# Digits and expert numbers of a routed expert layer read from PSUM by VectorE

## The chip, the cores and the metric

The kernel runs on one core of a Trainium2 chip. Such a core has TensorE (PE, the matrix engine), VectorE (DVE), ScalarE (ACT), GpSimd (POOL), SyncE (SP, which here only issues transfers), a main on-chip memory (SBUF, 128 partitions) and a small accumulator memory of eight banks (PSUM, here `bank[0]` to `bank[7]`) into which TensorE writes. The metric is the device time of one execution in microseconds (us); lower is better.

## The reference

Two layers of a hybrid network run over 128 context tokens and 256 latent tokens of width 1024. In each layer a mixer (short convolution, attention, Fourier transform) is followed by an expert layer with 16384 experts (128 x 128), from which each token uses 16 per head, over 8 heads:

```python
q = (hf @ w_pq).reshape(T, PEER_HEADS, 2, PEER_KEY_DIM)
s = jnp.einsum('thpd,hpnd->thpn', q, sub_keys)
s1, i1 = lax.top_k(s[:, :, 0], PEER_TOPK)       # 16 best of 128 first keys
s2, i2 = lax.top_k(s[:, :, 1], PEER_TOPK)       # 16 best of 128 second keys
cand_s = s1[..., :, None] + s2[..., None, :]    # 16 x 16 pairs
cand_i = i1[..., :, None] * PEER_KEYS + i2[..., None, :]
top_s, pos = lax.top_k(cand_s, PEER_TOPK)       # 16 best pairs
e_idx = jnp.take_along_axis(cand_i, pos, axis=-1)
gate = jax.nn.softmax(top_s, axis=-1)
# then per token: a = gelu(u[e_idx] . x) * gate; out = sum a * v[e_idx]
```

The step in question is the one that turns `pos` into `e_idx`. A position is a pair of digits, a and b, each 0 to 15, and the expert is given by the numbers i1[a] and i2[b].

## The kernel before, in words

The weights come from HBM as panels of 128 x 1024 float32, four at a time in a ring (`raw`). A panel that needs full precision is used as the sum of two parts: ScalarE rounds it (`split_hi`, L404) and VectorE or GpSimd subtracts to get the rest (`split_lo`, L409). TensorE then does 24 matmuls for it: 16 with the high part (L562, L563) and 8 with the low part (L569), the last 8 waiting for `split_lo`. There are two buffers of each part, so a panel's parts can be made only once the panel two before it has been used.

After the mixer, a layer goes through these stages:

1. *Queries and first ranking.* TensorE computes the queries and the key scores, and VectorE takes the 16 best of 128 for each head, side and token block (L1578 to L1585). The results go to `vals` and `idxs` (L1592); `idxs` is bf16 in SBUF.
2. *Ranking of pairs, beside the first expert products.* TensorE works through 16 groups of four panels of `peer_u` (`scores_u`). ScalarE makes the high parts and applies gelu to the products (L1110), and GpSimd makes **all** low parts until group 11, since VectorE is ranking. VectorE runs `rank_experts` three times, once per block of 128 tokens, `t` = 0 for the context and 1, 2 for the latent tokens. It is a straight sequence: candidate sums (L1604), the 16 best (L1612 to L1617), the digits of their positions (L1625 to L1635), then the lookup. The lookup makes, for each of the two digits, a one-hot of 128 x 16 = 2048 elements by comparing the digit with 0..15 (`iota`, L1639), multiplies it by the numbers of the experts (L1644) and sums over 16 (L1647). Between, ScalarE computes the exponentials of the gates, at a fixed place in its own program (`top_exps`, behind every third group of panels), for which VectorE waits at L1649.
3. *Context rows.* From group 8 GpSimd gathers, between the splits, rows of `peer_u` and `peer_v` for the context tokens, 1 MB a row index (`gather`, L1260 and L1263); it waits for the first rank. From group 11 VectorE takes the rows (L1681 a dot product, L1675 an accumulation) and half of the low parts again, so its first L409 stands behind all three ranks.
4. *Gates for the latent tokens*, from the other two ranks (L1706 to L1744), then the closing products.

Nothing plans the order: each engine's program is written out by hand, and semaphores tie them. On VectorE `order.step` counts an instruction and, unless told otherwise, waits until it has completed before the next is issued; a loop's body must declare the number of its steps (`LAYER_STEPS`). Banks 0 and 1 take the expert products in stage 2; banks 4 to 7 serve the key scores before and some transposes after; banks 2 and 3 are not used from the last query panel of stage 1 until stage 4.

Of the kernel before, what the change touches and what calls it, by code (L numbers as in the profile page):

```python
# [35 lines left out]
P = 128  # L36
# [14 lines left out]
PH = 8  # L51
NK = 128
TOPK = 16
HK = PH * TOPK
# [72 lines left out]
def build(nc, panels, closing, mod_panels, rows, x_in, c_in, vecs, g_final, k_cache, v_cache, bias_in, mask_in, dft_in,  # L127
# [19 lines left out]
    iota, o = place("iota", o, P)  # L147
# [79 lines left out]
    idxs, o = place("idxs", o, TT * 2 * PH * TOPK, BF16)  # L227
# [13 lines left out]
    bank = [nc.alloc_psum_tensor(f"bank{i}", [P, 512], F32) for i in range(8)]  # L241
# [118 lines left out]
    def col(t, n, width=T):  # L360
        return t[:, n * width:(n + 1) * width]
# [928 lines left out]
    def _(dve):  # L1290
        V = nc.vector
        order = Order()
# [82 lines left out]
            dve.wait_ge(mod_loaded[s % 2], (n + 1) * 16)  # L1375
            modulation(V, col(mod_raw, s % 2, D), col(waste, s % 2, D), block, mod_used[s % 2])

        LAYER_STEPS = 344
        with dve.Fori(0, DEPTH) as l:
            layer = order.enter(l, 0, LAYER_STEPS)  # L1380
            add_bias(l, SHIFT1 * KT, 2 * KT)
# [211 lines left out]
                order.leave(inner, COUNT["pq"], steps)  # L1593


            def rank_experts(t, i1, i2, gate):
                width = 2 * PH * TOPK
                vt = vals[:, bass.ds(t * width, width)].rearrange("p (h c r) -> p h c r", h=PH, c=2)
                it = idxs[:, bass.ds(t * width, width)].rearrange("p (h c r) -> p h c r", h=PH, c=2)
                grid = [P, PH, TOPK, TOPK]  # L1600
                sums_of = cand[:, :].rearrange("p (h n) -> p h n", h=PH)
                for (c0, c1), (a0, a1), nb in (((0, NWIDE), (0, WIDE), TOPK), ((NWIDE, NCAND), (WIDE, TOPK), NARROW)):
# [6 lines left out]
                for r in range(2):  # L1609
# [3 lines left out]
                    for h in range(PH):  # L1613
                        b8, c = col(best, h, TOPK)[:, 8 * r:8 * r + 8], col(src, h, n2)
# [22 lines left out]
                eq3 = [col(eq, c, HK * TOPK).rearrange("p (n j) -> p n j", j=TOPK) for c in range(2)]  # L1637
                for c in range(2):
                    order.step(V.tensor_tensor(eq3[c], col(pos_f, c, HK).unsqueeze(2).broadcast_to([P, HK, TOPK]),  # L1639
                                               iota[:, 0:TOPK].unsqueeze(1).broadcast_to([P, HK, TOPK]),  # L1640
                                               ALU.is_equal), wait=(c == 1))
                for c in range(2):
                    e4 = col(eq, c, HK * TOPK).rearrange("p (h k j) -> p h k j", h=PH, k=TOPK)
# [2 lines left out]
                for out, c in ((i1, 0), (i2, 1)):  # L1646
# [4 lines left out]
                return V.tensor_tensor(gate.rearrange("p (h r) -> p h r", h=PH), b3,  # L1651
                                       gsum[:, PH:2 * PH].unsqueeze(2).broadcast_to([P, PH, TOPK]), ALU.mult)

            r1, r2 = col(route, 0, HK), col(route, 1, HK)
            order.step(rank_experts(0, r1, r2, gate0_r[:, :]))
            order.step(V.scalar_tensor_tensor(r1, r1, float(NK), r2, ALU.mult, ALU.add))
# [141 lines left out]
            for kk in range(KT):  # L1798
                for m, (y, (beg, end)) in enumerate(zip((col(bank[kk // 4], kk % 4, P), col(bank[4 + kk // 2], kk % 2, TD)),
                                                        STREAMS)):  # L1800
                    c, xs = (GATE2 * KT + kk) * 2 + m, col(x, kk)[:, beg:end]
                    last = V.scalar_tensor_tensor(xs, y, modv[:, c:c + 1], xs, ALU.mult, ALU.add)
                last.then_inc(x_updated, 1)
            order.leave(layer, DEPTH, LAYER_STEPS)

# [124 lines left out]
```

## Time and profile before

| | us |
|---|---|
| median of 3 runs | 3153.89 |
| lowest, highest | 3150.53, 3156.28 |
| the profiled execution | 3151.03 |
| its span | 3149.2 |

| engine | busy us | share of the span |
|---|---|---|
| TensorE, matmuls | 3008.9 | 96% |
| VectorE | 2359.4 | 75% |
| GpSimd | 1266.6 | 40% |
| ScalarE | 1073.2 | 34% |

The mean granted TensorE clock is 0.987 of full speed. Busy shares are means over very different stages, so they say which engine matters on the whole and not what ends a wait in one stage; for that the windows and the order of time are read. The ranking of pairs takes place at about 699 to 834 us in the first layer and 2245 to 2379 us in the second.

### The profile page before, as it was taken

How to read it: one execution, taken by the hardware profiler on the slowest of the kernel's cores; microseconds unless marked ns; L12 is line 12 of the kernel's file. 1: busy time of each engine (PE TensorE's matmuls, PEld its weight loads, DVE VectorE, ACT ScalarE, POOL GpSimd, SP SyncE). 2: the span in 40 equal slices, each digit the busy share in tenths (PEclk: the TensorE clock that was granted, in tenths of full speed). 3: DMA queues.
4: the chain of work that ended last, by engine and by line, in shares of the span. 5: the costliest groups of instructions: out<-in, count | busy, mean ns of one | idle time of the engine just before them, and what ended most of it. 6: DMA issues, size and time to landing. Idle time of an engine off the chain costs nothing.

```text
span 3149.2 us, 59550 instructions
## 1 busy us (share of the span) xinstructions
PE 3008.9 (96%) x20080; PEld 2871.9 (91%) x20080; DVE 2359.4 (75%) x4234; ACT 1073.2 (34%) x1951; POOL 1266.6 (40%) x822
## 2 busy tenths in 40 slices
PE   3999999899999999999989999998999999999998
PEld 3999999898999999889989999998989999998897
DVE  7389763489988667987855996436889876699887
ACT  2333442345443222123333344333455322211232
POOL 1343322348830334445424332133688004344552
PEclk7999999999999999999999999999999999999999
DMA  6477632334763899999935775142358449999996
GB/s 218 148 235 250 229 94 88 106 107 161 253 247 127 297 366 360 369 364 406 405 121 184 246 253 177 59 137 85 130 185 297 171 159 354 367 350 369 385 417 260
DMA packets 163981, 750.88 MB, mean 238 GB/s; under 512 B 18065, under 2 KB 22545, under 8 KB 121873
## 3 DMA queue, kind: packets, MB, share of 16 engines
q1 hardware_dynamic: 119376, 467.98, 41.8%
q0 software_dynamic: 36864, 268.45, 21.9%
q10 hardware_dynamic: 7616, 12.98, 1.3%
q8 instruction: 56, 0.92, 0.1%
q14 instruction: 69, 0.56, 0.1%
HBM read 745.67 MB, written 3.67 MB: 238 GB/s over the span
## 4 chain that ended last, share of the span: by engine, by line
PE 75%; DVE 11%; issue 5%; ACT 3%; POOL 3%; DVEq 1%; DMA 1%; ACTq 0%; POOLq 0%; SPq 0%
PE bank L569 16%; PE bank L562 16%; PE bank L563 16%; PE bank L816 14%; DVE acc L1675 2%; DVE rowbuf L1681 2%; POOL split_lo L409 2%; PE bank L835 2%; PE bank L836 2%; PE bank L832 2%; ACT split_hi L404 2%; DVE hot L1729 1%; PE bank L808 1%; DVE split_lo L409 1%; DVE eq L1721 1%
## 5 line engine op out<-in xcount | busy, mean ns | idle before, releaser
L562 PE MATMUL bank<-h_hi,split_hi 128*128 128x256 f32 (+1 forms) x3648 | 1058.4, 311 | 4.9 <-ACT act_t L1110 4.8
L563 PE MATMUL bank<-h_lo,split_hi 128*128 128x256 f32 (+1 forms) x3648 | 1037.4, 306 | 0.0
L409 POOL TENSOR_TENSOR split_lo<-raw,split_hi 128x1024 fp32r<-128x1024 f32 x256 | 684.1, 2677 | 863.8 <-ACT split_hi L404 862.2
L404 ACT ACTIVATE split_hi<-raw 128x1024 fp32r<-128x1024 f32 x512 | 543.1, 1061 | 1211.2 <-PE bank L569 930.4
L562 PEld LDWEIGHTS bank<-h_hi,split_hi 128*128 128x128 f32 x3648 | 694.1, 190 | 9.2 <-ACT act_t L1110 6.7
L563 PEld LDWEIGHTS bank<-h_lo,split_hi 128*128 128x128 f32 x3648 | 693.7, 190 | 1.6
L569 PE MATMUL bank<-h_hi,split_lo 128*128 128x256 f32 (+1 forms) x3648 | 599.7, 306 | 21.0 <-POOL split_lo L409 21.0
L409 DVE TENSOR_TENSOR split_lo<-raw,split_hi 128x1024 fp32r<-128x1024 f32 x256 | 319.8, 1249 | 395.5 <-ACT split_hi L404 394.9
L816 PE MATMUL bank<-act_t,raw 128*128 (+1 forms) x2560 | 582.9, 381 | 0.0
L569 PEld LDWEIGHTS bank<-h_hi,split_lo 128*128 128x128 f32 x3648 | 543.7, 190 | 27.3 <-POOL split_lo L409 27.3
L816 PEld LDWEIGHTS bank<-act_t,raw 128*128 128x128 f32 x2560 | 475.9, 190 | 58.8
L1260 POOL COPY row_ring<-row_at 128x1 uint32 (+1 forms) x256 | 208.3, 814 | 666.0 <-DVE acc L1675 665.7
L1263 POOL DMA_INDIRECT rowbuf<-rows,row_ring x256 | 321.4, 1255 | 221.4 <-POOL row_ring L1260 208.3
L1681 DVE SCALAR_TENSOR_TENSOR rowbuf<-rowbuf,h 128x1024 f32<-128x1024 f32 x256 | 349.6, 1366 | 45.4 <-DMA rowbuf<-rows,row_ring 43.9
L1675 DVE SCALAR_TENSOR_TENSOR acc<-rowbuf,coef,acc 128x1024 f32<-128x1024 f32 x256 | 330.0, 1289 | 42.4 <-ACT coef L1119 41.9
L1117 ACT ACTIVATE dots_g<-dots 128x1 f32<-128x1 f32 (+1 forms) x256 | 51.3, 200 | 501.5 <-DVE rowbuf L1681 500.6
L425 DVE SCALAR_TENSOR_TENSOR waste<-mod_raw,silu_c 128x1024 bf16<-128x1024 f32 x96 | 157.4, 1639 | 22.6 <-DMA mod_raw<-mod_panels 22.2
L425 DVE SCALAR_TENSOR_TENSOR mod_raw<-mod_raw,silu_c 128x1024 f32<-128x1024 f32 x96 | 167.2, 1742 | 0.0
L808 PE MATMUL bank<-hot,hot 128*128 128x64 f16 x2048 | 148.2, 241 | 12.6 <-DVE hot L1729 12.6
L808 PEld LDWEIGHTS bank<-hot,hot 128*128 128x128 f16 x2048 | 130.7, 118 | 31.8 <-DVE hot L1729 21.1
L816 PE MATMUL bank<-act_t 128*128 (+1 forms) x512 | 120.4, 390 | 5.6 <-DVE act_t L1744 5.6
L835 PE MATMUL bank<-h_lo,split_hi 128*128 128x256 f32 x512 | 125.6, 283 | 0.0
(206 smaller groups left out, 3475.2 us busy)
## 6 DMA issues: line engine op xcount, KB each, us to landing
raw<-panels SPq DMA_DIRECT2D x640, 512.0 KB, 4.0
mod_raw<-mod_panels SPq DMA_DIRECT2D x96, 512.0 KB, 4.2
act_t<-closing SPq DMA_DIRECT2D x32, 1024.0 KB, 9.0
raw<-closing SPq DMA_DIRECT2D x32, 1024.0 KB, 8.9
raw<-mod_panels SPq DMA_DIRECT2D x16, 512.0 KB, 3.4
bias<-bias_in ACTq DMA_DIRECT2D x16, 256.0 KB, 2.7
rowbuf<-rows,row_ring POOLq DMA_INDIRECT x256, 9.1
silu_c<-c_in SPq DMA_DIRECT2D x3, 1024.0 KB, 7.2
```

The source lines that it names most:

```text
L404: nc.scalar.activation(col(split_hi, s % 2, D), col(raw, slot, D), ACT.Copy).then_inc(hi_ready[s], 1)
L409: eng.tensor_tensor(col(split_lo, s % 2, D), col(raw, slot, D), col(split_hi, s % 2, D).bitcast(F32), ALU.subtract).then_inc(lo_ready[s], 1)
L425: last = eng.scalar_tensor_tensor(waste if m == 0 else panel, panel, 1.0, col(silu_c, m, D), ALU.mult, ALU.mult, accum_out=modv[:, bass.ds ...
L562: mm(out, w_hi, rhs(rhs_hi, kk), start=(kk == 0), stop=False)
L563: mm(out, w_hi, rhs(rhs_lo, kk), start=False, stop=False)
L569: last = mm(out, w_lo, rhs(rhs_hi, kk), start=False, stop=(kk == KT - 1))
L808: last = mm(col(bank[2 + u % 2], t, CHUNK), w, seat_of(col(parts, c, BATCH * CHUNK)), start=(c == 0), stop=(c == PARTS - 1))
L816: m = mm(out_of(kk), col(panel_v, kk, P), act_t[:, bass.ds(act_at * TD, TD)], start=False, stop=False)
L1260: pool.tensor_copy(row_ring[:, b:b + 1], row_at[:, bass.ds(m, 1)]).then_inc(row_copied, 1)
L1263: pool.indirect_dma_start(col(rowbuf, b, ROW), None, rows, bass.IndirectOffsetOnAxis(ap=row_ring[:, b:b + 1], axis=0)).then_inc(rows_loade ...
L1675: V.scalar_tensor_tensor(acc0, half, coef[:, bass.ds(m, 1)], acc0, ALU.mult, ALU.add).then_inc(acc_done, 1)
L1681: V.scalar_tensor_tensor(half, half, 1.0, h0, ALU.mult, ALU.mult, accum_out=dots[:, bass.ds(i * RING + b, 1)]).then_inc(dot_ready, 1)
```

## The change

The digits 0..15 are copied once a layer from `iota` into `bank[3]`, and at the head of each rank the 256 expert numbers of its token block are copied from `idxs` (bf16, SBUF) into `bank[2]` (float32). The comparison then takes its second input from `bank[3]`, the product from `bank[2]`. One more counted step a layer makes `LAYER_STEPS` 345.

```diff
--- before.py
+++ after.py
@@ -1375,7 +1375,7 @@
             dve.wait_ge(mod_loaded[s % 2], (n + 1) * 16)
             modulation(V, col(mod_raw, s % 2, D), col(waste, s % 2, D), block, mod_used[s % 2])
 
-        LAYER_STEPS = 344
+        LAYER_STEPS = 345
         with dve.Fori(0, DEPTH) as l:
             layer = order.enter(l, 0, LAYER_STEPS)
             add_bias(l, SHIFT1 * KT, 2 * KT)
@@ -1593,10 +1593,13 @@
                 order.leave(inner, COUNT["pq"], steps)
 
 
+            width = 2 * PH * TOPK
+            digits, experts_of = bank[3][:, 0:TOPK], bank[2][:, 0:width]
+
             def rank_experts(t, i1, i2, gate):
-                width = 2 * PH * TOPK
+                V.tensor_copy(experts_of, idxs[:, bass.ds(t * width, width)])
                 vt = vals[:, bass.ds(t * width, width)].rearrange("p (h c r) -> p h c r", h=PH, c=2)
-                it = idxs[:, bass.ds(t * width, width)].rearrange("p (h c r) -> p h c r", h=PH, c=2)
+                it = experts_of.rearrange("p (h c r) -> p h c r", h=PH, c=2)
                 grid = [P, PH, TOPK, TOPK]
                 sums_of = cand[:, :].rearrange("p (h n) -> p h n", h=PH)
                 for (c0, c1), (a0, a1), nb in (((0, NWIDE), (0, WIDE), TOPK), ((NWIDE, NCAND), (WIDE, TOPK), NARROW)):
@@ -1637,7 +1640,7 @@
                 eq3 = [col(eq, c, HK * TOPK).rearrange("p (n j) -> p n j", j=TOPK) for c in range(2)]
                 for c in range(2):
                     order.step(V.tensor_tensor(eq3[c], col(pos_f, c, HK).unsqueeze(2).broadcast_to([P, HK, TOPK]),
-                                               iota[:, 0:TOPK].unsqueeze(1).broadcast_to([P, HK, TOPK]),
+                                               digits.unsqueeze(1).broadcast_to([P, HK, TOPK]),
                                                ALU.is_equal), wait=(c == 1))
                 for c in range(2):
                     e4 = col(eq, c, HK * TOPK).rearrange("p (h k j) -> p h k j", h=PH, k=TOPK)
@@ -1651,6 +1654,7 @@
                 return V.tensor_tensor(gate.rearrange("p (h r) -> p h r", h=PH), b3,
                                        gsum[:, PH:2 * PH].unsqueeze(2).broadcast_to([P, PH, TOPK]), ALU.mult)
 
+            order.step(V.tensor_copy(digits, iota[:, 0:TOPK]))
             r1, r2 = col(route, 0, HK), col(route, 1, HK)
             order.step(rank_experts(0, r1, r2, gate0_r[:, :]))
             order.step(V.scalar_tensor_tensor(r1, r1, float(NK), r2, ALU.mult, ALU.add))
```

On VectorE, where the first rank of a layer begins, there stood before (`cand` are the candidate sums, `best` and `pos` the 16 best and their positions, `REGISTER_ALU` a wait's bookkeeping):

```order
L1592 COPY idxs<-idx 128x4x3x16
L348 REGISTER_ALU
L1565 REGISTER_ALU
L1565 COMPARE_AND_BRANCH
L1604 TENSOR_TENSOR cand<-vals 128x8x64
L1604 TENSOR_TENSOR cand<-vals 128x8x48
```

and now, with line numbers of the changed file:

```order
L1592 COPY idxs<-idx 128x4x3x16
L348 REGISTER_ALU
L1565 REGISTER_ALU
L1565 COMPARE_AND_BRANCH
L1657 COPY bank<-iota 128x16
L348 REGISTER_ALU
L1600 CAST bank<-idxs 128x256
L1607 TENSOR_TENSOR cand<-vals 128x8x64
L1607 TENSOR_TENSOR cand<-vals 128x8x48
```

Two instructions are new, and only the first has a wait behind it. In the loop over the second and third rank the copy of the expert numbers stands at the same place, without that of the digits. The lookup on VectorE, `eq` being the one-hots and `route` the expert numbers chosen, read before:

```order
L1635 TENSOR_TENSOR pos_f<-pos_p,start 128x128
L348 REGISTER_ALU
L1639 TENSOR_TENSOR eq<-pos_f,iota 128x2048 x2
L348 REGISTER_ALU
L1644 TENSOR_TENSOR eq<-eq,idxs 128x2048 x2
L348 REGISTER_ALU
L1647 TENSOR_REDUCE route<-eq 128x128 x2
```

and now:

```order
L1638 TENSOR_TENSOR pos_f<-pos_p,start 128x128
L348 REGISTER_ALU
L1642 TENSOR_TENSOR eq<-pos_f,bank 128x2048 x2
L348 REGISTER_ALU
L1647 TENSOR_TENSOR eq<-eq,bank 128x2048 x2
L348 REGISTER_ALU
L1650 TENSOR_REDUCE route<-eq 128x128 x2
```

The instructions and their waits are the same; an input of each has moved. The other engines' programs are unchanged.

## Rows read from the trace of the kernel before

**Rows 1.** The page, part 1: busy us (share of span) xinstructions.

```profile
PE 3008.9 (96%) x20080; PEld 2871.9 (91%) x20080; DVE 2359.4 (75%) x4234; ACT 1073.2 (34%) x1951; POOL 1266.6 (40%) x822
```

**Rows 2.** Windows, ranking stretches: length, busy by engine, clock, DMA share, GB/s.

```profile
700.00:868.00 168.00, 156.10 (x1267) 152.68 (x1266) 157.06 (x282) 86.87 (x131) 148.13 (x64) 1.00 0.60 208
2246.00:2416.00 170.00, 158.30 (x1286) 154.88 (x1285) 159.07 (x283) 87.60 (x132) 149.99 (x65) 1.00 0.60 209
```

**Rows 3.** Windows around comparison and product: first, last, sum of six.

```profile
724.00:740.00 16.00, 13.66 (x108) 12.84 (x107) 15.93 (x6) 6.25 (x9) 16.00 (x5) 1.00 0.40 141
...
2360.00:2372.00 12.00, 9.21 (x72) 8.80 (x72) 11.71 (x4) 5.92 (x8) 12.00 (x4) 1.00 0.54 197
sum 80.00, PE 64.79 PEld 60.75 DVE 78.72 ACT 37.23 POOL 79.07; mean PE 10.80 PEld 10.13 DVE 13.12 ACT 6.21 POOL 13.18
```

**Rows 4.** Windows outside them in which TensorE idled.

```profile
744.00:752.00 8.00, 6.58 (x55) 6.38 (x54) 6.23 (x16) 6.19 (x8) 6.13 (x3) 1.00 0.45 153
784.00:788.00 4.00, 3.31 (x25) 2.90 (x25) 4.00 (x2) 3.96 (x5) 3.92 (x2) 1.00 0.52 180
800.00:804.00 4.00, 3.24 (x27) 3.04 (x26) 3.85 (x17) 1.49 (x3) 4.00 (x2) 1.00 0.90 302
828.00:832.00 4.00, 2.79 (x23) 2.59 (x22) 3.68 (x4) 1.33 (x2) 3.98 (x3) 1.00 0.88 282
2344.00:2348.00 4.00, 3.46 (x29) 3.26 (x28) 3.65 (x25) 1.33 (x2) 3.62 (x3) 1.00 0.78 223
```

**Rows 5.** Line L409 on GpSimd, 722.5 to 742.7: count, min/median/max ns.

```profile
L409 POOL TENSOR_TENSOR split_lo<-raw,split_hi x6: 2397/3384/4409, 722.6 to 740.2; 128x1024 fp32r<-128x1024 f32 x6
```

**Rows 6.** Comparison: one line's durations; VectorE's lines, second layer.

```profile
L1639 DVE TENSOR_TENSOR eq<-pos_f,iota x12: 2291/4412/4479, 722.2 to 2359.0; 128x2048 bf16<-128x2048 f32 x12
...
L1639 DVE TENSOR_TENSOR eq<-pos_f,iota 128x2048 bf16<-128x2048 f32 x6 | 22.1, 3726 | 0.1
L1644 DVE TENSOR_TENSOR eq<-eq,idxs 128x2048 bf16<-128x2048 bf16 x6 | 19.6, 3314 | 0.3
```

**Rows 7.** Instructions with one SBUF input: durations by line; order of time.

```profile
L1647 DVE TENSOR_REDUCE route<-eq x12: 2276/2282/2287, 735.5 to 2372.4; 128x2048 bf16 x8, 128x128 f32<-128x2048 bf16 x4
...
L1744 DVE SCALAR_TENSOR_TENSOR act_t<-bank,act_t x128: 676/683/691, 902.1 to 2924.4; 128x512 f32<-128x512 f32 x72, 128x512 f32 x56
...
L1532 DVE TENSOR_TENSOR branch<-gate,bank x32: 547/552/555, 492.8 to 2103.9; 128x384 f32<-128x384 f32 x32
...
154.16 0.62 DVE L1420 TENSOR_TENSOR cb_s<-conv,bank 128x128 f32<-128x128 f32 x2 [1.48 <-PE bank L569]
...
153.54 1.02 POOL L1202 TENSOR_TENSOR u_lo<-cb_s,u_hi 128x384 f32 x1 [3.42 <-ACT u_hi L900]
```

**Rows 8.** In order of time, first rank: start, us, engine, idle before it.

```profile
722.16 6.69 DVE L1639 TENSOR_TENSOR eq<-pos_f,iota 128x2048 bf16<-128x2048 f32 x2
728.88 6.61 DVE L1644 TENSOR_TENSOR eq<-eq,idxs 128x2048 bf16<-128x2048 bf16 x2
...
745.00 0.29 DVE L1649 TENSOR_REDUCE gsum<-best 128x8 f32<-128x128 f32 x1 [4.99 <-ACT best L1130]
...
743.36 1.28 ACT L1130 ACT_TABLE_LOAD   x1
...
748.65 0.38 ACT L1110 ACTIVATE act_t<-bank 128x256 f32 x1
...
749.09 0.39 PE L562 MATMUL bank<-h_hi,split_hi 128*128 128x256 f32 x1 [1.42 <-ACT act_t L1110]
```

**Rows 9.** Line L1627, a cast of 128 elements: min/median/max ns.

```profile
L1627 DVE CAST pos_p<-pos x6: 228/2374/2467, 713.9 to 2353.0; 128x128 f32<-128x128 uint32 x6
```

**Rows 10.** In order of time, VectorE's first split after the ranks.

```profile
843.58 1.22 DVE L409 TENSOR_TENSOR split_lo<-raw,split_hi 128x1024 fp32r<-128x1024 f32 x1
...
845.60 1.12 PE L569 MATMUL bank<-h_hi,split_lo 128*128 128x256 f32 x8
```

**Rows 11.** Window right behind the ranks, TensorE.

```profile
844.00:897.00 53.00, 52.34 (x437) 1.00 0.94 348
```

## The prediction

> **What bounds the kernel now.** I read the page first. TensorE is busy 96% of the span [rows 1], so an edit on VectorE can only pay where it removes a wait of TensorE. Next I asked for the stretch in which the experts are ranked, once per layer, by engine [rows 2]: 168 us in the first layer and 170 us in the second. In them TensorE is busy 156.10 and 158.30 us, so it idles 11.90 + 11.70 = 23.6 us. The granted clock is 1.00 in both, so no clock term comes in.
>
> Where the idle time lies: the windows around the digit comparison (L1639) and the product with the expert numbers (L1644) hold most of it, 80.00 - 64.79 = 15.2 us in six windows, three a layer, the first and last of which are shown [rows 3]. GpSimd is busy all through them (79.07 of 80). The other 8.4 us lie outside, in short windows [rows 4]: 1.42 us at 744 to 752, 0.69 at 784, 0.76 at 800, 1.21 at 828, 0.54 at 2344.
>
> Why TensorE waits there: in this stretch GpSimd makes the low half (split_lo) of every panel. In the window from 722.6 one takes 2.40 us at its fastest, 3.38 in the median and 4.41 at most [rows 5]. TensorE needs 24 matmuls a panel, and a matmul takes 156.10 us over 1267, 0.123 us [rows 2]: just under 3 us. GpSimd at 2.4 us keeps up with that, at 3.4 it doesn't. On VectorE the same stretch shows the mirror image: a comparison takes 2.29 us at its fastest and 4.41 in the median; the product takes 3.31 us in the mean [rows 6]. So each of the two engines stands still while the other runs: 2.29 + 2.1 is one GpSimd instruction waited out. The chain ends in TensorE waiting for split_lo.
>
> Which instructions do this: comparison and product have two inputs in SBUF. The reduction of as many elements right behind them has one, and it takes 2.276 to 2.287 us in all 12 cases, though GpSimd works beside it. The clearest row is L1420, a product of an SBUF tensor and a bank: two of them take 0.62 us at 154.16 while a GpSimd subtraction runs from 153.54 to 154.56, neither stretched [rows 7]. This is what the change makes of comparison and product.
>
> **The change part by part.**
>
> *Comparison and product (12 + 12 instructions in all).* Both now have one input in SBUF and one in a bank. The comparison keeps its 2048 elements at one a cycle. Its own time has the fastest row, 2.29 us; from the rows with a bank as input, 0.552 us for 384 elements and 0.683 for 512 [rows 7], the slope is 1.02 ns an element and 2048 elements come to 2.25 us. I take 2.29. The product read two 2-byte tensors and now reads a 4-byte one: I take 2.29 for it also. A layer's twelve then cost 12 x 2.29 = 27.5 us of VectorE in place of 22.1 + 19.6 = 41.7 [rows 6]: 14.2 us less a layer. The bounds are 2.25 us and, if a bank's broadcast read ran at half rate, 4.5 us, which is about the 4.48 of the slowest comparison.
>
> The Trainium skill has a rule against this edit (VectorE: DVE Perf Modes, "The perf-mode tier table"): a two-tensor operation on 2-byte SBUF data runs two elements a cycle, and any PSUM operand takes it to one. By it the product's own time rises, from 1.22 us on the page's figure to 2.29. No row here shows the product undisturbed, but 3.31 less a wait of 2.1 is 1.2, so the trace agrees. Its price is in the sum above: it is why the product gains only 1.0 us and not 2.1.
>
> *Copies added.* One copy of 256 expert numbers per rank (6) and one of 16 digits per layer (2). The nearest rows are casts of 128 elements: 0.23 us free, 2.47 us when held behind GpSimd [rows 9]. I take 0.35 and 0.2 us, 1.25 us a layer; the far end is 2.5 each, 10 us a layer. The copy of the expert numbers waits for nothing and nothing behind it uses it but the product, at the rank's end.
>
> On whether a copy from SBUF to a bank can be held by GpSimd, the Trainium skill (VectorE: DVE Perf Modes, "Mode 2×_2P") says that the mode which uses both ports for one tensor needs source and destination in SBUF. By that it would not be; no row here shows it.
>
> *What VectorE's time is worth.* By itself nothing. After the first rank of a layer VectorE already waits 4.99 us for ScalarE's exponentials [rows 8], so the 4 us won there (6.69 + 6.61 less 9.16 us) only lengthen that wait, save for what ScalarE comes earlier. VectorE's next duty towards TensorE is its first split_lo after the ranks, at 843.58 to 844.80, needed at 845.60 [rows 10]: 0.8 us to spare. It moves up by 2.3 us in the first rank, as much as TensorE, and ScalarE behind it, gain in the first window (16.00 - 13.66, [rows 3]), and by what the two others save, (41.7 - 13.3) - 8 x 2.29 = 10.1, less 0.7 for copies: 11.7 us. TensorE moves up 5.6 us by the sum below. So VectorE has 0.8 + 11.7 - 5.6 = 6.9 us to spare, which also covers copies at their far end (4.3 us more in those two ranks).
>
> *What TensorE gains.* GpSimd is no longer held in the six windows: their 15.2 us of idle go. What is late next: (a) ScalarE's exponentials, one in each rank. ScalarE loads the table, computes, loads the other table again (743.36 to 748.65), and TensorE waits 1.42 us for the activation behind it [rows 8]. Only the first of a layer shows its full price; the second and third came while TensorE was late anyway. In a steady stream all six cost 1.42: 8.5 us. (b) GpSimd's first three gathers of rows, each set between two splits. Unheld ones left 0.76 and 0.54 us idle, one right behind a held stretch 1.21 [rows 4]. I take the mean of the first two, 0.65 x 6 = 3.9 us. Idle left: 8.5 + 3.9 = 12.4 us. Gain: 23.6 - 12.4 = **11.2 us**. With gathers at 1.21 each (7.3) it is 7.8; if exponentials and gathers cost only the 8.4 us that show now, it is 15.2.
>
> *Does it arrive at the end?* Right behind, the DMA queues are nearly full: 0.94 of their time, 348 GB/s, from 844 to 897 [rows 11], with TensorE busy 52.34 of 53 us. But these transfers are asked for by the engines that move up (a free panel slot, a row consumed), so the whole stretch moves with them. Nothing later is tied to a fixed time.
>
> The sum: the profiled execution took 3151.03 us (span 3149.2); less 11.2 it is 3139.8. The median of the runs shown is 3153.89, 2.9 above it, so I predict **3142.7 us**.
>
> **The rivals.**
>
> *More: only what is seen now stays.* If the second and third exponentials and the gathers go on hiding in each other, the whole 15.2 us come: 3138.7. For it: they share ScalarE's and GpSimd's slack. Against: the exponentials' full price stands in the one place where TensorE ran free.
>
> *Less: gathers at 1.21.* 7.8 us: 3146.1.
>
> *Absorbed by the transfers.* If the nearly full queues can't start earlier (the 1 MB gathers now fall into a shorter stretch), about half of the gain comes back as a longer wait for the first panel of the gates' stage: 5.6 us, 3148.3. Against it: the DMA share of the ranking stretch is only 0.60 [rows 2].
>
> *The change doesn't do what it says.* If an instruction with one bank input still waits for GpSimd and holds it, the comparison stays and the product grows by 1.1 us x 12, and if TensorE sees half of these 13.2 us it is +6.6, 3160.5. Against it stand L1420 and the reductions [rows 7].
>
> *Slower: a bank's broadcast read at half rate.* At 4.5 us each, the eight instructions of the second and third rank take 36.0 in place of 28.4 us, 7.6 us more; the first rank's four add 4.7 and a copy less the 2.7 us of wait left there (4.99 - 2.3), 2.5; copies 0.7. VectorE's first split then ends 10.8 us later, and 0.8 are spare: TensorE is 10 us later per layer than now and the gain is gone too: +20, 3174. It decides from the point where the spare 6.9 us are used up, at 2.29 + 6.9/8 = 3.15 us an instruction; slower than before from about 3.9. Against it: 128 instructions of L1744 read a bank in a transposed order at 1.02 ns an element.
>
> **How the numbers follow.** Forecast 0.51, more 0.17, less 0.14, absorbed 0.10, does nothing 0.04, half rate 0.04. What a measurement of this kernel can tell from no change is about 0.2%, 6.3 us. Forecast, more and less are beyond it; absorbed lies within. Some of "less" may fall within too: faster 0.81, same 0.12, slower 0.07. Range: from the larger gain less 2.5 us for the spread of the runs shown (3150.53 to 3156.28), 3136, to just past the absorbed case, 3149.5.
>
> **What the next profile would show.** Comparison and product at 2.25 to 2.3 us each, their minimum and maximum within 0.1 us. GpSimd's split_lo in the ranks back at 2.4 us. TensorE idle in the ranking stretch down from 11.8 to about 6.2 us a layer, and what remains released by the activation behind the exponentials and by split_lo behind gathers. VectorE's wait for the exponentials up from 5.0 to about 6.5 us, its busy time down by some 26 us. Wrong I would be if comparison or product came out above 3.1 us, if the copies took 2 us each, or if TensorE's wait for a panel at the end of the dense stretch, near 897, grew by what the ranks save.

## The result, and the profile after

The changed kernel takes 3132.22 us (median of 4 runs, 3130.65 to 3133.20); beside it, on the same chip, the kernel before took 3154.18 us (4 runs, 3150.53 to 3156.28). The ratio is 0.9935, with a 95% interval of 0.9923 to 0.9948: 20.5 us less by the ratio, 22.0 by the medians. The span of the profiled execution fell from 3149.2 to 3130.4 us, 18.8 less. The forecast was a gain of 11.2 us and a range that ended at 3136.0, so the direction and the mechanism were right and the size was too small by almost half.

From the page of the kernel after: part 1, and three groups of part 5 (line, engine, operation; busy us, mean ns of one; idle before, and what ended it).

```profile
PE 3004.4 (96%) x20078; PEld 2870.1 (92%) x20080; DVE 2325.1 (74%) x4242; ACT 1074.3 (34%) x1951; POOL 1220.1 (39%) x822
...
L562 PE MATMUL bank<-h_hi,split_hi 128*128 128x256 f32 (+1 forms) x3648 | 1058.4, 311 | 8.2 <-ACT act_t L1110 8.1
...
L409 POOL TENSOR_TENSOR split_lo<-raw,split_hi 128x1024 fp32r<-128x1024 f32 x256 | 650.2, 2542 | 880.5 <-ACT split_hi L404 879.4
...
L569 PE MATMUL bank<-h_hi,split_lo 128*128 128x256 f32 (+1 forms) x3648 | 598.4, 306 | 4.1 <-POOL split_lo L409 4.1
```

Against [rows 1], VectorE is busy 34.3 us less and GpSimd 46.5 us less, while TensorE's busy time moved by only 4.5 us. (A second trace of the changed kernel has VectorE at 2338.3 and GpSimd at 1230.5 us, 21.1 and 36.1 less, so such sums hold only to some 10 us.) GpSimd did no less work: its 822 instructions are the same, it only stands still less. On the page of the kernel before, the group of L569 had 21.0 us of idle time behind split_lo where 4.1 are left here, and L562 had 4.8 us behind act_t (the output of ScalarE's gelu) where there are 8.2: what is late next is ScalarE.

The lines of the ranking answer to [rows 6, 7]. Durations by line after the change (min/median/max ns): comparison, product, reduction, and the two copies that were added.

```profile
L1642 DVE TENSOR_TENSOR eq<-pos_f,bank x12: 2280/2284/2291, 721.6 to 2344.1; 128x2048 bf16<-128x2048 f32 x12
L1647 DVE TENSOR_TENSOR eq<-eq,bank x12: 2279/2284/2289, 726.1 to 2348.6; 128x2048 bf16<-128x2048 bf16 x12
L1650 DVE TENSOR_REDUCE route<-eq x12: 2276/2281/2287, 730.6 to 2353.3; 128x2048 bf16 x8, 128x128 f32<-128x2048 bf16 x4
...
L1600 DVE CAST bank<-idxs x6: 428/428/430, 698.9 to 2316.6; 128x256 f32 x4, 128x256 f32<-128x256 bf16 x2
...
L1657 DVE COPY bank<-iota x2: 178/178/179, 698.7 to 2236.1; 128x16 f32<-128x16 f32 x2
```

No comparison or product stands behind GpSimd any more; all 24 lie within 12 ns, where the comparison had a median of 4412 ns. The copies into a bank are not held either. GpSimd's splits between 700 and 835 us take 3.27 us at most, where the longest took 4.41.

The ranking stretches, against [rows 2]: TensorE in the two windows (length, busy, matmuls, clock, DMA share, GB/s).

```profile
700.00:868.00 168.00, 163.59 (x1352) 1.00 0.64 230
2246.00:2416.00 170.00, 165.82 (x1370) 1.00 0.66 237
```

The number in brackets is the one to read. Busy time rose by 7.5 us in each window, but the matmuls rose from 1267 to 1352 and from 1286 to 1370: 169 in all, which at their spacing of 0.12 us is 20.3 us of work. That is the gain, and the busy time shows only three quarters of it (15.0 us). The changed kernel's second trace has 1351 and 1372.

Why this is so stands in a few rows of the kernel before, TensorE in order of time around one wait of 0.22 us.

```profile
737.19 0.28 PE L562 MATMUL bank<-h_hi,split_hi 128*128 128x256 f32 x1
737.31 0.28 PE L563 MATMUL bank<-h_lo,split_hi 128*128 128x256 f32 x1
737.81 1.22 PE L569 MATMUL bank<-h_hi,split_lo 128*128 128x256 f32 x8 [0.22 <-POOL split_lo L409]
738.87 0.28 PE L562 MATMUL bank<-h_hi,split_hi 128*128 128x256 f32 x1
...
740.79 1.12 PE L569 MATMUL bank<-h_hi,split_lo 128*128 128x256 f32 x8
741.75 0.28 PE L562 MATMUL bank<-h_hi,split_hi 128*128 128x256 f32 x1
```

Matmuls start 0.12 us apart, and each is booked for 0.28. The one at 737.31 counts as busy until 737.59, though the next could have started at 737.43: 0.16 us of every wait are hidden there. Behind the wait the group of eight takes 1.06 us to the next start (737.81 to 738.87), and without a wait 0.96 (740.79 to 741.75): another 0.10. Each wait costs 0.26 us more than is shown.

The waits of TensorE, before the change and after it (from 700 to 870: us in all, times, longest):

```profile
PE bank L569 <- POOL split_lo L409: 10.0, 14, 1.7
PE bank L562 <- ACT act_t L1110: 1.9, 2, 1.4
```

```profile
PE bank L562 <- ACT act_t L1110: 2.8, 2, 1.4
PE bank L569 <- POOL split_lo L409: 1.6, 3, 0.8
```

The two ways of counting agree in the first layer. Before: 11.9 us shown and 16 waits x 0.26 = 4.2 are 16.1; by matmuls, 168 / 0.12 = 1400 less 1267 is 133, or 16.0 us. After: 4.4 and 5 x 0.26 = 1.3 are 5.7; by matmuls 48, or 5.8 us.

### The profile page after: what moved, and what is told of

It reads as the page before. It is cut to its first block, busy times and chain, and to the rows that moved or that the text cites. A ratio compares the mean times of both kernels' runs of the same rounds, so it can differ in the third digit from the quotient of the medians.

```text
span 3130.4 us, 59550 instructions
## 1 busy us (share of the span) xinstructions
PE 3004.4 (96%) x20078; PEld 2870.1 (92%) x20080; DVE 2325.1 (74%) x4242; ACT 1074.3 (34%) x1951; POOL 1220.1 (39%) x822
## 4 chain that ended last, share of the span: by engine, by line
PE 71%; DVE 14%; issue 7%; DMA 4%; ACT 2%; DVEq 1%; POOL 1%; ACTq 0%; SPq 0%; POOLq 0%
PE bank L569 15%; PE bank L562 15%; PE bank L563 15%; PE bank L816 13%; DVE rowbuf L1685 3%; DMA raw<-panels 3%; DVE acc L1679 2%; PE bank L835 2%; PE bank L836 2%; PE bank L832 2%; DVE split_lo L409 2%; ACT split_hi L404 2%; DVE hot L1733 1%; PE bank L808 1%; DMA rowbuf<-rows,row_ring 1%
## 5 line engine op out<-in xcount | busy, mean ns | idle before, releaser
L562 PE MATMUL bank<-h_hi,split_hi 128*128 128x256 f32 (+1 forms) x3648 | 1058.4, 311 | 8.2 <-ACT act_t L1110 8.1
L409 POOL TENSOR_TENSOR split_lo<-raw,split_hi 128x1024 fp32r<-128x1024 f32 x256 | 650.2, 2542 | 880.5 <-ACT split_hi L404 879.4
L562 PEld LDWEIGHTS bank<-h_hi,split_hi 128*128 128x128 f32 x3648 | 694.0, 190 | 13.9 <-ACT act_t L1110 12.1
L409 DVE TENSOR_TENSOR split_lo<-raw,split_hi 128x1024 fp32r<-128x1024 f32 x256 | 319.6, 1249 | 408.3 <-ACT split_hi L404 408.0
L569 PE MATMUL bank<-h_hi,split_lo 128*128 128x256 f32 (+1 forms) x3648 | 598.4, 306 | 4.1 <-POOL split_lo L409 4.1
L569 PEld LDWEIGHTS bank<-h_hi,split_lo 128*128 128x128 f32 x3648 | 544.9, 190 | 5.9 <-POOL split_lo L409 5.9
L1260 POOL COPY row_ring<-row_at 128x1 uint32 (+1 forms) x256 | 199.4, 779 | 677.5 <-DVE acc L1679 677.2
L1117 ACT ACTIVATE dots_g<-dots 128x1 f32<-128x1 f32 (+1 forms) x256 | 51.3, 200 | 480.0 <-DVE rowbuf L1685 479.0
L425 DVE SCALAR_TENSOR_TENSOR mod_raw<-mod_raw,silu_c 128x1024 f32<-128x1024 f32 x96 | 178.2, 1856 | 0.0
L808 PE MATMUL bank<-hot,hot 128*128 128x64 f16 x2048 | 148.2, 241 | 12.4 <-DVE hot L1733 12.4
L808 PEld LDWEIGHTS bank<-hot,hot 128*128 128x128 f16 x2048 | 130.5, 118 | 31.8 <-DVE hot L1733 20.9
L425 DVE SCALAR_TENSOR_TENSOR waste<-mod_raw,silu_c 128x1024 bf16<-128x1024 f32 x96 | 137.4, 1432 | 26.7 <-DMA mod_raw<-mod_panels 26.1
L836 PE MATMUL bank<-h_hi,split_lo 128*128 128x256 f32 x512 | 125.6, 283 | 0.0
```

The costliest lines, as they stand in the source:

```text
L409: eng.tensor_tensor(col(split_lo, s % 2, D), col(raw, slot, D), col(split_hi, s % 2, D).bitcast(F32), ALU.subtract).then_inc(lo_ready[s], 1)
L425: last = eng.scalar_tensor_tensor(waste if m == 0 else panel, panel, 1.0, col(silu_c, m, D), ALU.mult, ALU.mult, accum_out=modv[:, bass.ds ...
L562: mm(out, w_hi, rhs(rhs_hi, kk), start=(kk == 0), stop=False)
L569: last = mm(out, w_lo, rhs(rhs_hi, kk), start=False, stop=(kk == KT - 1))
L808: last = mm(col(bank[2 + u % 2], t, CHUNK), w, seat_of(col(parts, c, BATCH * CHUNK)), start=(c == 0), stop=(c == PARTS - 1))
L1260: pool.tensor_copy(row_ring[:, b:b + 1], row_at[:, bass.ds(m, 1)]).then_inc(row_copied, 1)
```

## The experiments

The table gives for each kernel its ratio to the kernel before on the same chip, with its interval, what that is in us of about 3153, and from its trace the two stretches from the start of the first rank's maxima to the first matmul of the gates (L808 of the kernel after), one a layer. In the kernel before they are 196.8 and 195.5 us. Each stretch is read from one trace, while a median has 4 to 10 runs behind it; the traces of "product alone" and "all small operands" are of the slowest of their runs, that of "product wide" of the fastest of its ten.

| kernel | median (range, runs) | ratio (95%) | us | stretches |
|---|---|---|---|---|
| the change | 3132.22 (3130.65-3133.20, 4) | 0.9935 (0.9923-0.9948) | -20.5 | 186.0, 185.7 |
| comparison alone | 3134.37 (3132.84-3137.06, 4) | 0.9949 (0.9932-0.9965) | -16.1 | 186.9, 186.6 |
| product alone | 3147.52 (3143.51-3149.43, 10) | 0.9984 (0.9975-0.9994) | -5.0 | 194.5, 193.4 |
| product wide, in SBUF | 3144.83 (3140.47-3149.63, 10) | 0.9979 (0.9970-0.9989) | -6.6 | 189.8, 189.2 |
| exponentials as copies | 3133.50 (3131.92-3134.92, 4) | 0.9946 (0.9929-0.9963) | -17.0 | 187.2, 186.8 |
| comparisons twice | 3140.75 (3138.21-3142.34, 4) | 0.9957 (0.9941-0.9974) | -13.6 | 188.0, 191.7 |
| loop written out | 3132.01 (3125.64-3134.44, 4) | 0.9928 (0.9911-0.9944) | -22.7 | 183.1, 184.3 |
| all small operands | 3133.63 (3129.78-3137.47, 4) | 0.9932 (0.9916-0.9949) | -21.4 | 187.3, 188.0 |
| both of these | 3126.17 (3124.20-3128.81, 4) | 0.9915 (0.9899-0.9932) | -26.8 | 183.4, 183.4 |
| the change, again | 3132.27 (3131.05-3132.97, 5) | 0.9932 (0.9918-0.9946) | -21.4 | 186.5, 185.4 |
| loop written out, again | 3128.66 (3124.56-3130.63, 5) | 0.9918 (0.9904-0.9931) | -25.9 | 183.1, 184.4 |
| both, again | 3123.28 (3122.03-3126.95, 4) | 0.9905 (0.9889-0.9920) | -30.0 | 183.5, 183.4 |

The change shortens the stretches by 10.8 + 9.8 = 20.6 us, which is the whole gain.

**The comparison alone.** The product keeps its operand in SBUF, and the copy of the expert numbers goes.

```diff
-                V.tensor_copy(experts_of, idxs[:, bass.ds(t * width, width)])
-                it = experts_of.rearrange("p (h c r) -> p h c r", h=PH, c=2)
+                it = idxs[:, bass.ds(t * width, width)].rearrange("p (h c r) -> p h c r", h=PH, c=2)
```

> Only the comparison reads its digits from the bank; the product stays with two SBUF inputs. Theory 1 (the hold: TensorE loses what a held GpSimd split exceeds its slack of about 1 us, so the instruction that holds GpSimd for 2.3 us costs most and the one that holds it for 1.2 us little): about 15 of the 20 us come, 3139 against 3154; splits beside the product still 3.4 us. Theory 2 (VectorE's time itself is what pays, in proportion to the 16.8 and 11.9 us that comparison and product lose): about 12 us, 3142.

It has most of the gain: 16.1 us, and 9.9 + 8.9 = 18.8 of the 20.6 in the stretches. The interval of the ratio, 11 to 21 us, holds the forecasts of both theories (15 and 12); it is the stretches that speak for the first. The product is held again, and GpSimd's splits with it, but by less (durations by line, the second from 700 to 835):

```profile
L1646 DVE TENSOR_TENSOR eq<-eq,idxs x12: 1290/2784/3430, 726.4 to 2348.9; 128x2048 bf16<-128x2048 bf16 x12
...
L409 POOL TENSOR_TENSOR split_lo<-raw,split_hi x44: 2375/2411/3384, 698.8 to 830.1; 128x1024 fp32r<-128x1024 f32 x44
```

The first row also gives what no row of the kernel before did: the product undisturbed, 1.29 us. In a bank it takes 2.28. The Trainium skill's rule that a two-tensor operation on 2-byte SBUF data runs at twice the rate and loses it with a PSUM operand (VectorE: DVE Perf Modes, "The perf-mode tier table") agrees with both rows. The operand in the bank is also twice as wide here, and no run has a 2-byte one there, so these rows don't show which of the two takes the rate away. A product of 1.29 us makes a split take at most 3.38 us where TensorE uses a panel in 24 x 0.12 = 2.9. That is 0.5 us late, not the 1.5 of a split of 4.41.

**The product alone.** The digits stay in SBUF.

```diff
-                                               digits.unsqueeze(1).broadcast_to([P, HK, TOPK]),
+                                               iota[:, 0:TOPK].unsqueeze(1).broadcast_to([P, HK, TOPK]),
...
-            order.step(V.tensor_copy(digits, iota[:, 0:TOPK]))
```

> Only the product reads the expert numbers from the bank; the comparison stays with two SBUF inputs. Theory 1: about 5 us, 3149, splits beside the comparison still 4.4 us. Theory 2: about 8 us, 3146.

5.0 us (the interval is 1.9 to 7.9: the first theory's 5 lies in it, the second's 8 just outside), and 2.3 + 2.1 = 4.4 in the stretches. Comparisons hold GpSimd as before (splits up to 4419 ns, from 700 to 835):

```profile
L409 POOL TENSOR_TENSOR split_lo<-raw,split_hi x43: 2360/2411/4419, 699.3 to 834.1; 128x1024 fp32r<-128x1024 f32 x43
```

TensorE's waits in the same stretch are half as many as before, 7 for 14, and 6.5 us for 10.0:

```profile
PE bank L569 <- POOL split_lo L409: 6.5, 7, 1.7
```

Part of what this kernel loses is not the hold. Behind its longest wait, 1.74 us in the one layer and 1.76 in the other, TensorE's granted clock falls for some us to the lower of its two levels (1.2 of 2.4 GHz), and matmuls start 0.21 us apart (windows, TensorE alone: length, busy, matmuls, clock, DMA share, GB/s):

```profile
812.00:820.00 8.00, 6.26 (x40) 0.79 0.58 209
2360.00:2368.00 8.00, 6.24 (x40) 0.79 0.58 204
```

The panel's 24 matmuls from the end of the wait to the next start take 4.46 and 4.47 us there, where 2.88 + 0.10 would do: 1.5 us a layer. The kernel before has waits as long (1.7 and 1.8) and keeps its clock, so this comes on top in this kernel alone. Without it the product alone would have some 7.4 us of stretch.

The parts don't add up: 18.8 + 4.4 = 23.2 against 20.6, or 26 with the clock taken out. That each leaves the splits some room to catch up, which the two then share, would explain it; no run shows it.

**The place or the width of the product's operand.** Comparison as in the change; the expert numbers are copied to float32 as there, but to SBUF.

```diff
+    experts_sb, o = place("experts_sb", o, 2 * PH * TOPK)
...
-            digits, experts_of = bank[3][:, 0:TOPK], bank[2][:, 0:width]
+            digits, experts_of = bank[3][:, 0:TOPK], experts_sb[:, :]
```

> As the full change, but the expert numbers are copied to a float32 tensor in SBUF instead of a bank: the product loses its two-elements-a-cycle rate and keeps two SBUF inputs. It separates the place of the operand from its width. Theory 1: the product takes 2.29 us of its own plus a wait, about 4.4, holds GpSimd as the comparison did, and most of the full change's gain is gone: 3147 to 3152. A theory in which the gain is the comparison's alone: 3139, as with the comparison alone.

Both forecasts missed, 3147 to 3152 and 3139; the measured median lies between them. But it is not the wider operand that helps, it is its place. In SBUF the wide product takes 2454/3906/4482 ns and loses 5.5 us of stretch against the comparison alone, where it was narrow in SBUF. In the bank, as wide, it gained 1.8. The medians, 3144.8 against 3134.4, say more than that, but these runs scatter over 9 us, and the spans (3138.6 and 3132.6), the first from the fastest of its ten runs, say 6.0.

**The exponentials.** ScalarE copies in place of taking the exponential, so that it never changes its table. The gates' softmax is left out of what is computed.

```diff
-                nc.scalar.activation(best[:, :], best[:, :], ACT.Exp).then_inc(top_exp, 1)
+                nc.scalar.activation(best[:, :], best[:, :], ACT.Copy).then_inc(top_exp, 1)
```

> The full change, with the exponentials of the gates replaced by a plain copy, so that ScalarE loads no other table (the gates are left out by this; the expert numbers stay right). In the changed kernel's trace TensorE waits 1.42 us behind each of the first two exponentials of a layer and not behind the third. If that is their whole price, this takes 5.7 us off the changed kernel: 3126 to 3127. If what comes after can't follow (VectorE's first split has only 0.8 us to spare), it takes 2 us or less off: 3130 to 3131.

The table loads go and nothing is gained, 17.0 us against 20.5 (the intervals overlap); both forecasts, 3130 to 3131 the higher, were too low. The trace shows what took their place. Four instructions of this kernel in order of time, on three engines:

```profile
802.20 5.57 DVE L1637 SCALAR_TENSOR_TENSOR start<-pos_f,start 128x128 f32<-128x128 f32 x1
...
826.87 1.22 DVE L1685 SCALAR_TENSOR_TENSOR rowbuf<-rowbuf,h 128x1024 f32<-128x1024 f32 x1 [0.27 <-DVE acc L1672]
...
828.13 0.20 ACT L1117 ACTIVATE dots_g<-dots 128x1 f32<-128x1 f32 x1 [5.06 <-DVE rowbuf L1685]
...
829.93 0.39 PE L562 MATMUL bank<-h_hi,split_hi 128*128 128x256 f32 x1 [2.53 <-ACT act_t L1110]
```

In the third rank a short instruction of VectorE with two inputs in SBUF stood 5.57 us behind GpSimd, in the change 0.29. VectorE came to its first dot product at 826.87 and not at 824.20, ScalarE waited 5.06 us for it, its queue has split_hi and act_t behind that wait, and TensorE waited 2.53 us. In the second layer the longest waits are the same, 5.1 and 2.5. So ScalarE's wait at L1117 is VectorE's first duty towards TensorE, not its first split at L409, as I had it.

**VectorE's spare time.** In the second and third rank each comparison is done twice, the same result written again: 9.1 us more of VectorE a layer, none of it held.

```diff
-                for c in range(2):
+                for c in [0, 1] * times:
...
-                rank_experts(t, part(0), part(1), part(2)).then_inc(route_ready, 1)
+                rank_experts(t, part(0), part(1), part(2), times=2).then_inc(route_ready, 1)
```

> The full change, with the two comparisons of the second and third rank of each layer done twice (4 x 2.28 = 9.1 us more on VectorE per layer, none of it holding GpSimd). If VectorE has the 6.9 us to spare that the prediction worked out, TensorE waits 2.2 us more per layer: 4 to 5 us over the changed kernel, 3136 to 3137. If it has only the 0.8 us that the changed kernel's trace shows before its first split, all of it arrives but that: 16 to 17 us, 3148 to 3149. If VectorE's time is worth nothing at all: 3132.

Of the 9.1 us, 2.0 arrive in the first layer's stretch and 6.0 in the second's, and the median is 8.5 us above the change's (6.9 by the ratios). So some 7 us are free in the first layer. In the second, less than the 6.0 is VectorE's doing, as the clock adds to it (below). ScalarE and TensorE show the same path as above. ScalarE's wait for the first dot, first and second layer:

```profile
829.69 0.20 ACT L1117 ACTIVATE dots_g<-dots 128x1 f32<-128x1 f32 x1 [3.43 <-DVE rowbuf L1685]
...
2372.10 0.20 ACT L1117 ACTIVATE dots_g<-dots 128x1 f32<-128x1 f32 x1 [6.54 <-DVE rowbuf L1685]
```

TensorE's wait for act_t at the same two places (820 to 835, 2350 to 2380):

```profile
PE bank L562 <- ACT act_t L1110: 0.9, 1, 0.9
...
PE bank L562 <- ACT act_t L1110: 4.0, 1, 4.0
```

Behind the wait of 4.01 us the granted clock falls to the lower level, 0.54 and 0.60 in the windows from 2372 and 2376 (TensorE, windows and then order of time):

```profile
2372.00:2376.00 4.00, 2.10 (x10) 0.54 0.00 0
2376.00:2380.00 4.00, 4.00 (x23) 0.60 0.43 140
...
2373.89 0.58 PE L562 MATMUL bank<-h_hi,split_hi 128*128 128x256 f32 x1 [4.01 <-ACT act_t L1110]
2374.28 0.41 PE L563 MATMUL bank<-h_lo,split_hi 128*128 128x256 f32 x1
...
2379.18 0.28 PE L562 MATMUL bank<-h_hi,split_hi 128*128 128x256 f32 x1
```

The 24 matmuls between 2373.89 and 2379.18 take 5.29 us where 2.88 + 0.10 would do: 2.3 us of the 6.0 are the clock's. What VectorE had to spare in the second layer is then about 9.1 - 3.7 = 5.4 us, an estimate from these rows, against 6.9 in the prediction.

In three places now, 5.06, 3.43 and 6.54 us of ScalarE's wait give 2.5, 0.9 and 4.0 of TensorE's: 2.5 us less each time. This is what ScalarE has in hand at that point.

**ScalarE's loop written out.** The order of its work stays, the loop over the three exponentials is unrolled.

```diff
-            with act.Fori(0, TT) as t:
+            for t in range(TT):
```

> The full change, with ScalarE's loop over the three exponentials written out, which takes away the table load that stands at the head of each turn (1.28 us behind the first and second exponential). Like leaving the exponentials out, but with all of the computation in place. If TensorE's 1.42 us behind each of them is a price by itself: 3126 to 3127. If VectorE, 0.8 us from being late, sets the end of the ranks now: 3131 to 3132, as the run with a plain copy in place of the exponentials.

In the change ScalarE loads a table three times around the first exponential (in order of time):

```profile
739.40 1.28 ACT L1130 ACT_TABLE_LOAD   x1
740.69 0.31 ACT L1130 ACTIVATE best<-best 128x128 f32<-128x128 f32 x1
741.02 1.28 ACT L404 ACT_TABLE_LOAD   x1
742.32 1.06 ACT L404 ACTIVATE split_hi<-raw 128x1024 fp32r<-128x1024 f32 x1
743.40 1.28 ACT L1110 ACT_TABLE_LOAD   x1
744.69 0.38 ACT L1110 ACTIVATE act_t<-bank 128x256 f32 x1
```

The one at 741.02 is ahead of a plain copy, the first instruction of the loop's next turn. Written out it is gone, and two of a layer with it:

```profile
739.66 1.28 ACT L1130 ACT_TABLE_LOAD   x1
740.95 0.31 ACT L1130 ACTIVATE best<-best 128x128 f32<-128x128 f32 x1
741.17 1.04 ACT L404 ACTIVATE split_hi<-raw 128x1024 fp32r<-128x1024 f32 x1
742.23 1.28 ACT L1110 ACT_TABLE_LOAD   x1
```

The median of these first runs is no lower than the change's (3132.01 against 3132.22, with 9 us between its fastest and slowest run). In the trace TensorE's waits for act_t from 700 to 835 are gone too (2.8 us in the change; 1.8 us behind split_lo are left), and the stretches are 2.9 and 1.4 us shorter. In the second layer VectorE's first dot came later again, ScalarE waited 3.43 us for it and TensorE 0.9, which is one reason for the smaller number there. Run again beside the change on one chip it is 3.6 us faster (3128.66 against 3132.27), and its slowest run (3130.63) is under the change's fastest (3131.05).

**All small operands of the rank in banks.** The values, the groups' sums and the two position tensors go there too, so that hardly any instruction of the rank has two inputs in SBUF.

```diff
+                order.step(V.tensor_copy(values_of, vals[:, bass.ds(t * width, width)]))
...
-                V.tensor_copy(pos_p[:, :], pos[:, :])
+                V.tensor_copy(pos_pb, pos[:, :])
```

> The full change, and the rank's smaller operands moved to the two banks as well (the candidate values, the sums and reciprocals of the gates, the positions and the start of their row), so that the short instructions, each of which waits up to 2.4 us for a GpSimd split and up to 5.4 us for its gathers, have one SBUF tensor at most. VectorE's ranks get shorter by 5 to 10 us per layer. If only TensorE's own stalls of 4.4 us per layer set the time: 3131 to 3133, no gain. If VectorE's lateness is what holds the stage: 3127 or less.

VectorE is busy 18.8 us less than in the change (32.0 less than in the change's second trace) and the time is the same: the time it wins is spent in waits (in order of time, third rank):

```profile
816.08 0.29 DVE L1656 TENSOR_REDUCE bank<-best 128x8 f32<-128x128 f32 x1 [8.46 <-ACT best L1130]
...
818.40 6.14 DVE L1689 SCALAR_TENSOR_TENSOR rowbuf<-rowbuf,h 128x1024 f32<-128x1024 f32 x1 [0.27 <-DVE acc L1676]
```

It waits 8.46 us for the exponential, and its first dot, which reads two tensors in SBUF, is held till 824.5. That it gains nothing to shorten VectorE's work alone is shown; why the stretches even grew by 1.3 and 2.3 us is not. It does not happen in the ranks: in 135 us from 700 and from 2240 TensorE does 1077 and 1079 matmuls here, 1076 and 1078 in the change. Of the second layer's 2.3 us, 1.5 are its longest wait before the gates, for VectorE's one-hots (`hot`): 3.7 us where the change has 2.2.

**Both together.** The diffs of the two above.

> Both: VectorE's ranks shorter and ScalarE's two table loads gone. If both limits stand close together, as the changed kernel's trace says, only this kernel gains by it: the 2.8 us per layer behind the exponentials go, 3126 to 3127, while each alone gains 1 us at most. If each gain is independent, it is the sum of the two runs before.

3126.17 us, the fastest. To settle differences of a few us, three kernels ran again in five rounds on one chip, in which the kernel before took 3153.42 us (9 runs, 3149.24 to 3157.07).

> The full change once more, as the measure for the two runs beside it on the same chip. 3132 against 3153.

> ScalarE's loop over the exponentials written out, on the full change. In its first trace the ranking stretches were 2.7 and 1.4 us shorter, but the time stood at 3132.0, with runs from 3125.6 to 3134.4. If the gain is real and only hidden by that spread: 2 to 4 us under the full change. If it is given back behind the ranks: within 1 us of it.

> Written-out exponentials and the rank's small operands in the banks. If the two limits stand close together: 5 to 6 us under the full change, 3126 to 3127, as in its first run. If the first run was a lucky draw of the spread behind the ranks (2 us per layer): 2 to 4 us under it, as the written-out loop alone.

The change 3132.27, with the loop written out 3128.66, with both 3123.28: 9.0 us under the change and 30.1 under the kernel before. The last version beats both kernels. Its further 5.4 us over the written-out loop do not lie in the ranks (366.8 us of stretch against 367.4), but outside them, and the traces don't place them: between the two stretches the version with both is 2.3 us shorter than the written-out loop in the first pair of traces and 5.7 in the second, behind the second stretch 2.8 us shorter and then 1.2 us longer.

## Why the prediction was right in its direction and short in its size

*The step that failed* is a pair of terms, the idle time there is and the idle time that stays. Of the 9.1 us between the 11.2 forecast and the 20.3 that the matmuls show, the first is 5.3 and the second 3.8.

*The idle time there is.* "In them TensorE is busy 156.10 and 158.30 us, so it idles 11.90 + 11.70 = 23.6 us." The idle time was 16.0 + 15.7 = 31.7 us, by 133 and 131 matmuls that are missing at 0.12 us each. The count stood in the same row as the busy time [rows 2], and the prediction even divided the one by the other and got 0.123 where the steady spacing is 0.12, without asking what the 0.003 was: over 1267 matmuls it is 4 us a layer. Before the change 31.7 - 23.6 = 8.1 us were hidden in this way, and after it 11.4 - 8.6 = 2.8 still are, so 5.3 us of the gain could not be seen in busy time.

*The idle time that stays*: "In a steady stream all six cost 1.42: 8.5 us", and 3.9 for the gathers. In the same units as the forecast, by busy time, 12.4 us were to stay and 4.4 + 4.2 = 8.6 did. Four exponentials cost 1.42 us each and the third of each layer nothing, because its turn of the loop is the last and lacks a table load (2.8 us too much); the six waits for split_lo took 1.6 + 1.3 = 2.9 (1.0 too much).

The forecast can't be saved by putting 31.7 in for the 23.6 alone. Its twelve waits would have hidden 12 x 0.26 = 3.1 us as well, and counted alike on both sides the sum is 31.7 - 15.5 = 16.2, which gives 3137.7 us. Only with both terms right is it 31.7 - 11.4 = 20.3, and 3133.6 us, beside a measured 3132.22. The list of windows outside the lookup [rows 4] also accounts for 4.6 us of the 8.4 that it was said to explain.

*Comparison and product* came at 2.28 and 2.28, forecast 2.29 each. *The copies* took 0.43 and 0.18 us, forecast 0.35 and 0.2. *VectorE's busy time* fell by 34.3 in one trace and 21.1 in the other, forecast 26; the twenty-four instructions give 28.7 of it and the copies take 2.9 back, which is the forecast's 26, and the rest moves from trace to trace with the holds of its other instructions. *GpSimd's splits* did not all come back to 2.4 us: the longest in a rank still takes 3.27.

*What VectorE's time is worth*: nothing by itself, as said, and the spare time of 6.9 us was near for one layer (7) and somewhat too much for the other (about 5). But it was worked out to the wrong point, the first split, when the first dot comes earlier and ScalarE waits for it. *The wait for the exponentials* grew from 4.99 to 5.97 us, forecast 6.5.

*It arrives at the end*: the stretches won 20.6 us, the run about 20. The rival of the absorbing transfers is refuted, and so are the rivals in which a bank operand does nothing or is read at half rate, by the rows of L1642 and L1647. The rival named "more" forecast 15.2 us, and by busy time, its own unit, 15.0 came. That is luck in part: it had the second and third exponentials and the gathers hidden in each other, but the second cost its full 1.42, the third had nothing to hide, and each gather still cost some 0.5. It could not see the other 5.3 us any more than the forecast could.

The hold itself is what the Trainium skill describes (SBUF — State Buffer, "Who interferes with whom"): a VectorE instruction with two SBUF inputs and a GpSimd instruction that reads SBUF contend, while one with at most one SBUF input is left alone as long as it runs in no mode that takes both ports. The rows of the three kernels that put an operand back agree for the one, and those of the change for the other. The same section counts copies and casts among those that can take both ports. The trace agrees here too: the cast of [rows 9] has a single SBUF input, writes to SBUF, and takes up to 2.47 us, while the six copies into `bank[2]` take 0.43 each time.

*What stays open*: why the version with all small operands gains nothing alone and 5.4 us with the loop written out, and how the time outside the ranks comes to differ between kernels whose code is the same there. From the end of the first stretch to the start of the second the change takes 1351.3 us in one trace and 1349.4 in the other, the version with both 1351.8 and 1346.6. The clock is a rival that was not followed up. In windows of 8 us from 100 us on, those with a granted clock under 0.985 add up (one less the clock, times 8) to 22.1 us in the change and 27.3 in the version with all small operands, whose span is 5.3 us longer. TensorE idles in part of these windows, so the sum is no price.

## What to carry to other kernels

When VectorE and GpSimd work side by side, look for the long VectorE instructions with two inputs in SBUF and put the small, reused one in an idle PSUM bank: it pays even where VectorE's own rate halves, if the engine that GpSimd feeds is the bound. Count a bound engine's idle time by its instructions times their steady spacing, not by what busy time leaves, since each wait hides some of itself; and count what will stay idle in the same way. Look behind a loop's head on ScalarE for a table load that a straight run of the same instructions doesn't need.

## What was not expected of the hardware

A copy of 8 elements a partition can take 5.38 us. In the kernel after, VectorE and GpSimd in order of time:

```profile
792.77 5.38 DVE L1624 COPY gsum<-best 128x8 f32<-128x8 f32 x1
...
792.21 1.12 POOL L1263 DMA_INDIRECT rowbuf<-rows,row_ring  x1 [0.98 <-POOL row_ring L1260]
793.37 2.39 POOL L409 TENSOR_TENSOR split_lo<-raw,split_hi 128x1024 fp32r<-128x1024 f32 x1
795.71 5.02 POOL L409 TENSOR_TENSOR split_lo<-raw,split_hi 128x1024 fp32r<-128x1024 f32 x2
...
798.21 2.52 POOL L409 TENSOR_TENSOR split_lo<-raw,split_hi 128x1024 fp32r<-128x1024 f32 x1
```

It began while GpSimd issued a gather, and ended at 798.15, two splits later: both of them started behind it, and the third starts at 798.21 (the last row; the one above shows it and the second together). An instruction that is held can thus be overtaken, which the kernel with the exponentials as copies shows again with 5.57 us, and the one with all small operands with 6.14. Which instruction is hit depends on the kernel: the same copy takes 5.40 us in the change's second trace and 5.35 with the comparison alone, another instruction is hit in the two kernels just named. So an edit worth 1 or 2 us in a rank can be outweighed by a hold that has moved, and its own rows alone don't show its worth.
